# Second half of the next phase's second low part: from VectorE, inside the norm, to GpSimd

### What is the reference?

```python
def rmsnorm(x, g):
    y = x * lax.rsqrt(jnp.mean(x * x, axis=-1, keepdims=True) + EPS)
    return y * g

def ffn_half_step(s, m, i, norm_g, w_in, w_out):
    h = modulate(rmsnorm(s, norm_g), m, i)
    gu = h @ w_in
    y = (jax.nn.silu(gu[..., :D_FF]) * gu[..., D_FF:]) @ w_out
    return s + 0.5 * gate(m, i) * y
```

### Which lines change?

Pool is GpSimd, DVE is VectorE. A new function `rest_half` on GpSimd subtracts the second half of the unit's columns, after ScalarE's second half (`s_hi`) and VectorE's first half (the new semaphore `s_halflo`). It is called once for each of the ten gaps, in the order of the program. VectorE's loop in `scale_norm` no longer has the subtraction. A local variable is renamed from `n` to `w`.

```diff
+        s_halflo = sem("s_halflo")
...
         @block.gpsimd
         def _(pool):
+            n = Count()
+
+            def rest_half(name):
+
+                ph = by_name[name]
+                s, slot, half = ph.s0 + 1, ph.g[1] % RAW, ph.el // 2
+                cols = slice(half, ph.el)
+                pool.wait_ge(s_hi, s + 1)
+                pool.wait_ge(s_halflo, n("half", 1))
+                pool.tensor_tensor(wlo[:, s % 2, cols], raw[:, slot, cols], f32(whi[:, s % 2, cols]),
+                                   ALU.subtract).then_inc(s_lo, 1)
+
...
+            rest_half("1.0.glu")
             pool.wait_ge(s_turned, 4 + row_turns)
...
                 if l:
+                    rest_half(f"1.{l}.glu")
                     pool.wait_ge(s_ya, l)
...
+                rest_half(f"1.{l}.up")
...
             for l in range(DEPTH):
+                rest_half(f"2.{l}.ffn1.up0")
+                rest_half(f"2.{l}.in")
                 pool.wait_ge(s_accfree, by_name[f"2.{l}.in"].t0)
...
                 pool.memset(u2[:, :, :, SEQ + 1:], 0.0).then_inc(s_pad2, 1)
+                rest_half(f"2.{l}.ffn2.up0")
...
-            def rest_second(ph, part):
+            def rest_second(ph):
 
                 s, slot, half = ph.s0 + 1, ph.g[1] % RAW, ph.el // 2
-                cols = slice(part * half, part * half + half)
-                if part == 0:
-                    dve.wait_ge(s_half, n("half", 1))
-                else:
-                    dve.wait_ge(s_hi, s + 1)
-                ins = dve.tensor_tensor(wlo[:, s % 2, cols], raw[:, slot, cols], f32(whi[:, s % 2, cols]), ALU.subtract)
-                if part == 1:
-                    ins.then_inc(s_lo, 1)
+                dve.wait_ge(s_half, n("half", 1))
+                dve.tensor_tensor(wlo[:, s % 2, 0:half], raw[:, slot, 0:half], f32(whi[:, s % 2, 0:half]),
+                                  ALU.subtract).then_inc(s_halflo, 1)
...
-            def scale_norm(spec, flat=False, second=None):
+            def scale_norm(spec, flat=False):
...
-                    if second and e == 4:
-                        rest_second(second, 1)
```

More of the change, by code:

```diff
@@ L802, in _ @@
                 pool.dma_start(sink[:, l, :], A["swa_sink"][l:l + 1, :].broadcast_to([P, 4])).then_inc(s_sink, 16)
+            rest_half("1.0.glu")
             pool.wait_ge(s_turned, 4 + row_turns)
-            a, n = where[BLOCK1[0]][0], t1.shape[1]
-            pool.dma_start(t1[:, :], tables[:, a:a + n]).then_inc(s_tab1, 16)
+            a, w = where[BLOCK1[0]][0], t1.shape[1]
+            pool.dma_start(t1[:, :], tables[:, a:a + w]).then_inc(s_tab1, 16)
             for l in range(DEPTH):
                 if l:
+                    rest_half(f"1.{l}.glu")
                     pool.wait_ge(s_ya, l)
@@ L845, in _ @@
             for l in range(DEPTH):
+                rest_half(f"2.{l}.ffn1.up0")
+                rest_half(f"2.{l}.in")
                 pool.wait_ge(s_accfree, by_name[f"2.{l}.in"].t0)
-                a, n = where[BLOCK2[0]][0], t2.shape[1]
-                pool.dma_start(t2[:, :], tables[:, a:a + n]).then_inc(s_tab2, 16)
+                a, w = where[BLOCK2[0]][0], t2.shape[1]
+                pool.dma_start(t2[:, :], tables[:, a:a + w]).then_inc(s_tab2, 16)
                 pool.memset(u2[:, :, :, 0:1], 0.0).then_inc(s_pad2, 1)
                 pool.memset(u2[:, :, :, SEQ + 1:], 0.0).then_inc(s_pad2, 1)
+                rest_half(f"2.{l}.ffn2.up0")
         @block.tensor
@@ L2066, in _ @@
                 add_square(norm_x(1, ("g_mix", 0), h1_hi, h1_lo), c)
-            rest_second(phases[0], 0)
+            rest_second(phases[0])
             flatten(norm_x(1, ("g_mix", 0), h1_hi, h1_lo))
@@ L2075, in _ @@
                 nm = f"1.{l}."
-                scale_norm(norm_x(1, ("g_mix", l), h1_hi, h1_lo), flat=(l == 0), second=by_name[nm + "glu"])
+                scale_norm(norm_x(1, ("g_mix", l), h1_hi, h1_lo), flat=(l == 0))
                 mod_out(("gap", nm + "glu"))
@@ L2219, in _ @@
                             add_square(spec, 6 + m)
-                rest_second(by_name[nm + "up"], 0)
-                scale_norm(spec, second=by_name[nm + "up"])
+                rest_second(by_name[nm + "up"])
+                scale_norm(spec)
                 mod_out(("gap", nm + "up"))
@@ L2269, in _ @@
                 add_square(spec, DC - 1)
-                rest_second(by_name[f"1.{l + 1}.glu"] if l < DEPTH - 1 else by_name["2.0.ffn1.up0"], 0)
+                rest_second(by_name[f"1.{l + 1}.glu"] if l < DEPTH - 1 else by_name["2.0.ffn1.up0"])
             alo0 = FC * DEPTH
@@ L2285, in ffn @@
                 def ffn(name, nseg, spec, s_i, after, after_ph):
-                    scale_norm(spec, second=by_name[name + ".up0"])
+                    scale_norm(spec)
                     mod_out(("gap", name + ".up0"))
@@ L2318, in ffn @@
                     if after_ph is not None:
-                        rest_second(after_ph, 0)
+                        rest_second(after_ph)
                 ffn(nm + "ffn1", 2, norm_mod(l, 0, 2), 0, norm_mod(l, 1, 2), by_name[nm + "in"])
-                scale_norm(norm_mod(l, 1, 2), second=by_name[nm + "in"])
+                scale_norm(norm_mod(l, 1, 2))
                 mod_out(("gap", nm + "in"))
@@ L2424, in _ @@
                             add_square(spec, 6 + m)
-                rest_second(by_name[nm + "ffn2.up0"], 0)
+                rest_second(by_name[nm + "ffn2.up0"])
                 if last:
```

### What did one profiled run look like?

How to read it: one execution, slowest core, us unless ns; L and a number is a source line. 1 busy time by engine, 2 the same in 40 slices (tenths; PEclk the granted TensorE clock), 3 DMA queues, 4 the chain that set the end, 5 groups by cost and what they waited for, 6 DMA issues and landing times.

```text
span 2705.0 us, 47365 instructions
## 1 busy us (share of the span) xinstructions
PE 2578.7 (95%) x19887; PEld 2252.0 (83%) x19887; DVE 1482.9 (55%) x2170; ACT 1035.0 (38%) x1411; POOL 76.4 (3%) x108
## 2 busy tenths in 40 slices
PE   6998999999899999999999999999999999898998
PEld 5998999899889978888776678888788888776998
DVE  4787786787678563333525564333543333546555
ACT  4445464555456432122334432122332222444433
POOL 4003000000200000000000000000000000000000
PEclk9999999999999999999999999999999999999999
DMA  7477765757676552432426542332342433554572
GB/s 207 162 251 165 210 181 161 220 193 228 162 213 172 166 161 80 115 95 74 158 79 196 157 125 79 103 107 72 119 129 75 120 88 92 164 164 132 152 204 91
DMA packets 613576, 393.61 MB, mean 146 GB/s; under 512 B 47804, under 2 KB 609656, under 8 KB 613270
## 3 DMA queue, kind: packets, MB, share of 16 engines
q1 hardware_dynamic: 609552, 383.03, 48.7%
q0 software_dynamic: 2816, 6.53, 1.2%
q10 hardware_dynamic: 1029, 1.47, 0.1%
HBM read 389.94 MB, written 1.05 MB: 145 GB/s over the span
## 4 chain that ended last, share of the span: by engine, by line
PE 87%; DVE 6%; ACT 3%; issue 2%; POOL 1%; DVEq 1%; ACTq 0%; POOLq 0%
PE acc L917 12%; PE acc L918 12%; PE acc L919 12%; PE scores L917 6%; PE scores L918 6%; PE scores L919 6%; PE scores L958 3%; PE scores L960 3%; PE scores L959 3%; PE acc L958 3%; PE acc L960 3%; PE acc L959 3%; DVE wlo L1842 2%; PE stat L1085 2%; ACT whi L1378 1%
## 5 line engine op out<-in xcount | busy, mean ns | idle before, releaser
L1378 ACT ACTIVATE whi<-raw 128x2048 fp32r<-128x2048 f32 (+2 forms) x336 | 567.5, 1690 | 848.1 <-PE acc L919 236.3
L1842 DVE TENSOR_TENSOR wlo<-raw,whi 128x2048 fp32r<-128x2048 f32 (+2 forms) x315 | 653.5, 2075 | 245.4 <-ACT whi L1378 244.9
L917 PE MATMUL acc<-h_hi,whi 128*128 128x256 f32 (+1 forms) x2084 | 671.6, 322 | 19.8 <-DVE x L2217 7.8
L918 PE MATMUL acc<-h_lo,whi 128*128 128x256 f32 (+1 forms) x2084 | 663.3, 318 | 0.0
L919 PE MATMUL acc<-h_hi,wlo 128*128 128x256 f32 (+1 forms) x2084 | 662.6, 318 | 0.0
L917 PEld LDWEIGHTS acc<-h_hi,whi 128*128 128x128 f32 x2084 | 395.7, 190 | 58.1 <-DVE wlo L1842 13.6
L918 PEld LDWEIGHTS acc<-h_lo,whi 128*128 128x128 f32 x2084 | 396.1, 190 | 28.4 <-issue 1.2
L919 PEld LDWEIGHTS acc<-h_hi,wlo 128*128 128x128 f32 x2084 | 396.0, 190 | 27.5
L917 PE MATMUL scores<-h_hi,whi 128*128 128x256 f32 (+1 forms) x928 | 310.6, 335 | 0.1
L918 PE MATMUL scores<-h_lo,whi 128*128 128x256 f32 (+1 forms) x928 | 309.0, 333 | 0.0
L919 PE MATMUL scores<-h_hi,wlo 128*128 128x256 f32 (+1 forms) x928 | 309.0, 333 | 0.0
(11 more groups left out here) (302 smaller groups left out, 3487.8 us busy)
## 6 DMA issues: line engine op xcount, KB each, us to landing
raw<-in_ffn_w_in_dram SPq DMA_DIRECT2D x176, 512.0 KB, 5.0
raw<-in_w_mod_dram SPq DMA_DIRECT2D x72, 1024.0 KB, 5.2
raw<-in_w_in_dram SPq DMA_DIRECT2D x62, 1024.0 KB, 5.8
raw<-in_w_up_dram SPq DMA_DIRECT2D x88, 512.0 KB, 5.1
raw<-in_ffn_w_out_dram SPq DMA_DIRECT2D x64, 704.0 KB, 4.7
raw<-in_w_down_dram SPq DMA_DIRECT2D x32, 704.0 KB, 4.8
raw<-in_w_out_dram SPq DMA_DIRECT2D x16, 1024.0 KB, 5.9
raw<-in_w_branch_dram SPq DMA_DIRECT2D x16, 512.0 KB, 6.9
```

Of the source, the lines that this page charges most:

```text
L917: pe.matmul(bank, wh, hi[:, c0 + k, 0:width], start=(k == 0), stop=False)
L918: pe.matmul(bank, wh, lo[:, c0 + k, 0:width], start=False, stop=False)
L1378: return act.activation(out_, in_, ACT.Copy, **kw)
L1842: dve.tensor_tensor(wlo[:, s % 2, 0:el], raw[:, slot, 0:el], f32(whi[:, s % 2, 0:el]), ALU.subtract).then_inc(s_lo, 1)
```

### How long did it take before?

| what | before |
|---|---|
| median of 3 runs | 2709.87 us (2707.84 to 2711.51) |
| the profiled execution | 2706.84 us, span 2705.0 us |
| TensorE busy | 2578.7 us, 95% |
| VectorE busy | 1482.9 us, 55% |
| ScalarE busy | 1035.0 us, 38% |
| GpSimd busy | 76.4 us, 3% |
| halves of the low part on VectorE | 20, 1222 ns each in the mean |
| stretch 1327 to 1350 us (a gap of 512 columns) | TensorE 19.17 of 23.00 us busy, granted clock 1.00 |
| stretch 2491 to 2510 us (a gap of 256 columns) | TensorE 15.14 of 19.00 us busy, granted clock 0.82; its first product with a chunk starts at 2496.26 us, 3.44 us after it fell idle |

### Did it help?

About level: a run takes 0.15% less time than it did.

| what | before | after |
|---|---|---|
| median of 20 runs each | 2709.18 us | 2705.56 us (2700.02 to 2710.72) |
| ratio, 95% interval | | 0.9985 (0.9979 to 0.9992) |
| the profiled execution | 2706.84 us | 2708.87 us, span 2707.0 us |
| VectorE busy | 1482.9 us | 1475.4 us |
| GpSimd busy | 76.4 us | 100.0 us |

The kernel is 3.6 us faster by the medians, 0.15% by the ratio. The two profiled executions stand the other way round (span 2705.0 us before, 2707.0 us after): one run lies anywhere in a spread of 10 us, so the profiles are read here gap by gap.

What follows compares the result with a forecast made beforehand. Bound by TensorE (95% busy), and by VectorE's chunks in a large norm's gap only where TensorE runs short of them. Sum: -4.4 - 0.9 - 0.8 + 0.5 + 1.0 = -4.6 us, so 2705.3 us, within 2701.5 to 2709.5 us.

Steps and rivals of the forecast that it cites:

- Four wide gaps at 1.1 us, the fifth at 0.9 us: 512-wide gaps: VectorE's second half leaves the path, about 1.1 us in each of four (4.4 us), estimated 0.9 us in the fifth.
- GpSimd's reads hold back VectorE's two-operand operation: While GpSimd runs, VectorE's operations with two SBUF operands wait; last 256-wide gap's first `hf` 1.0 us late, TensorE idle.
- The 0.1 us charged to each wide gap: Wide gaps: GpSimd ends just before the first `hf`, so little harm, 0.1 us a gap, +0.5 us in the sum.
- The five narrow gaps give 0.8 us in all: 256-wide gaps: smaller gain, 0.8 us for all five, as most have modulation products or half-speed TensorE behind which chunks pile up.
- The second unit is read later, so GpSimd's slowness costs nothing: The second unit is read several us later, so GpSimd's 2.4 us for 128x1024 itself costs nothing.

### Why the total was predicted well and two of its parts were missed

The kernel became 3.6 us faster (2709.18 to 2705.56 us, ratio 0.9985), where 4.6 us were forecast. The main cause is as forecast: in the five gaps of the 512-column part TensorE waited for VectorE's chunks, and each of these gaps is 1.0 us shorter without the 1.2 us subtraction. With GpSimd used in these five gaps alone the kernel took 2704.55 us, ratio 0.9985 as well. But the whole change holds three more effects, and two of them, some 3 to 5 us each, nearly cancel.

- **Four wide gaps at 1.1 us, the fifth at 0.9 us.** Right in mechanism: 30.77 to 29.77 us and the like, and 19.72 to 18.73 us in the fifth, 5.0 us in all against 5.3 us. What a gap gains doesn't all reach the total, though, and that the prediction left out. Behind the wide gap at 1327 us TensorE's granted clock is 0.66 over a stretch of 5 us, where the kernel before has 1.00, and the stretch to the next gap takes 223.41 us instead of 221.39 us. All five profiled kernels in which this gap was shortened to 29.8 us take 223.0 to 223.4 us there; all four in which it was not take 221.4 to 221.8 us. Why the clock dips then is not shown, and each kernel has one profile only.
- **GpSimd's reads hold back VectorE's two-operand operation.** Right in mechanism. In the wide gaps GpSimd ended before the first `hf`. In the last narrow gap the first pair of `hf` took 1.55 us instead of 0.88 us, so the first chunk came 0.67 us late, where 1.0 us was forecast. That the gap grew by just 1.0 us (18.43 to 19.45 us) is in part luck: the rest is TensorE's clock. In two later kernels with the same 1.55 us pair, one with the bias loads and one with the context's load back in its old place, the gap took 18.75 and 17.99 us, at a granted clock of 0.83 and 0.89 where the change had 0.78. With GpSimd's operation cut to 16 columns the pair was back at 0.88 us. With GpSimd held 1.2 us longer the wait appeared in the wide gaps too, which took 30.66 to 31.13 us, and the kernel took 2712.86 us (some 3 us of that lie elsewhere, between the gaps at 490 and 750 us). The Trainium skill's page "SBUF — State Buffer", section "Who interferes with whom", says that a VectorE instruction with two SBUF inputs contends with a GpSimd instruction that reads SBUF, and one with at most one SBUF input outside the two-port modes does not. By that rule `hf` should wait and the transpose should not, and the traces agree: with GpSimd held longer the first `hf` took 1.38 us against 0.48 us, and the transpose 0.71 us in both cases. The 0.1 us charged to each wide gap for this was not there.
- **The five narrow gaps give 0.8 us in all.** This is the step that failed. It looked only at VectorE and TensorE inside the gap, and not at what stands behind the new operations on GpSimd's own queue. There it did two things. It held back the 16 small loads of the second layer's bias table from 262.6 us to 495.7 us, where they run beside weight loads; a low part then came 3.3 us late near 518 us. With those loads back in their old place and all else as changed, the wait was gone and the kernel took 2701.82 us, ratio 0.9975. Late bias loads alone don't make the wait: with 16 columns in place of the half, given as done 2.8 us after the start of that gap's first half (3.9 us in the change), they left at 495.75 us and no such wait followed. And it moved the 1 MB load of the context from before the gap at 750 us to behind the second half, out of the way of the modulation products: that gap fell from 20.36 to 17.25 us. With that load back in its old place the kernel took 2711.06 us, ratio 1.0002, and the gap 20.80 us. The gain that was forecast for these gaps did not show: with GpSimd used in the narrow gaps alone the kernel took 2710.18 us, ratio 1.0004 (0.9995 to 1.0012).
- **The second unit is read later, so GpSimd's slowness costs nothing.** Right for TensorE, but it left out that finishing the unit also gives back its buffer. With GpSimd's half cut to 16 columns, and so done 2 us sooner, the next weight loads started 2 us sooner and the kernel became slower (2711.01 us); with the same 16 columns given as done at about the change's time it took 2703.29 us. How the early loads cost that much is open. In the one profile three wide gaps are longer by 1.9, 3.4 and 4.7 us, but a wait of 4.14 us behind the last of these is gone, and that run was the fastest of twelve. That GpSimd takes 2.4 us may thus help the change; the kernel that leaves columns out can't prove it, as it frees the engines too.

The lengths of the parts named so far add up: -5.0 (five wide gaps) + 1.0 (last gap) + 3.5 (stretch from 490 to 750 us, with the bias loads) - 3.1 (the gap at 750 us, with the context's load) = -3.6 us, the difference of the medians. That this fits to a tenth is luck. The two profiled executions that these lengths come from differ by +2.0 us and not by -3.6 us: 5.6 us lie in parts outside the sum, above all +2.7 us between the starts of the first two gaps, +2.0 us behind the gap at 1327 us and +1.0 us behind that at 2318 us. The first of these stretches lies anywhere from 262.5 to 267.8 us in the nine profiles. The first stack's other gaps moved too, by up to 1.9 us between these two profiles, and not by what was changed in them: the gap at 289 us took 19.20 us before and 17.43 us in the kernel with the change in the wide gaps alone. The medians of different calls give 4.6 to 5.5 us for the context's load and 2.7 to 3.7 us for the bias loads.

By what way a busy set of DMA engines delays the last modulation products is not held apart by a run, but the traces point one way. The idle time is marked "issue", so no semaphore is seen to end it. In the nine profiles there are 42 such stops of more than 0.9 us among modulation products, from 0.97 to 4.20 us long. Each has just one transfer of 16 KB on the DMA queue of kind "instruction" (q8) in it or in the 2 us before it, and TensorE goes on 1.2 to 1.6 us after that transfer ends. In the gap at 750 us the transfer starts 1.9 us later when the context's load is ahead of it. This fits a TensorE that has run out of instructions and waits for the next ones behind data. The records don't name the engine that the transfer serves.

### What carries over to other kernels?

Before work is moved onto an idle engine, read that engine's whole queue: a wait placed in order holds back every load behind it, and here that was worth as much as the work moved. Ask also when the new place gives a buffer back, since a load that starts 2 us earlier can land on a stretch that can't bear it, or remove a wait further on. Follow what a stretch gains beyond the stretch: here a dip of the clock 67 us behind one gap came in four of the five profiles that shortened it, and in none of the others. And when a total comes out as forecast, compare the parts, because two misses of opposite sign look like a hit.

### What did the runs show of the hardware that was not expected?

- TensorE's run of 192 small modulation products stops near its end with no semaphore to wait for: 1.1 to 1.7 us in the wide gap at 1327 us, 2.8 to 3.3 us at 750 us with the context's load ahead, 4.2 us with weight and table loads ahead at a DMA share of 1.05. What the DMA engines do during the stop doesn't set its length: it was 1.45 us in the gap at 1327 us both before, at a DMA share of 0.00, and after, at 0.82. It ends 1.2 to 1.6 us after a 16 KB transfer of the "instruction" queue.
- After such a stop of 4.2 us the granted clock of the next 5 us was 0.66, with products of 512 columns at 0.63 us instead of 0.39 us: the 1.2 GHz level for the first eight of them.
- A VectorE operation with two operands in SBUF that met GpSimd's subtraction ended 0.28 to 0.29 us after that subtraction, in all 22 cases of the nine profiles, whether it was held for 0.7 us or for up to 1.9 us.
- Sixteen small loads issued by GpSimd beside weight loads came with a lower rate of the DMA engines, 248 GB/s between 505 and 515 us where the kernel before had 339 GB/s, at the same share of busy time (1.08 and 1.07).
